# Gate and up matrices with eight neighbouring rows on one partition

**Profiler page.** One profiled execution on the slowest core, in us unless ns is written; L12 is line 12 of the kernel. 1 busy time (PEld: TensorE's weight loads), 2 busy tenths in 40 slices (PEclk: granted clock), 3 DMA queues, 4 the chain that ended last, 5 costly groups with the idle time before them and its releaser, 6 DMA issues.

```text
span 960.2 us, 11406 instructions
## 1 busy us (share of the span) xinstructions
PE 907.5 (95%) x4536; PEld 541.5 (56%) x4536; DVE 275.1 (29%) x735; ACT 181.0 (19%) x406; POOL 89.8 (9%) x77
## 2 busy tenths in 40 slices
PE   6999999998999999999899999999989999999993
PEld 5988858997474434444343776855644444434431
DVE  2455513456151111111111402433431111211114
ACT  2332121213021111111011112553201111101001
POOL 0020504542020000000000400000110000000001
PEclk9999999999999999999999999999999999999997
DMA  9933342002666979999999862202999799999981
GB/s 331 379 120 146 99 165 89 1 1 95 256 236 231 383 264 347 386 396 392 396 393 395 300 209 99 73 17 88 382 368 379 273 359 372 392 397 392 396 313 45
DMA packets 107801, 248.51 MB, mean 259 GB/s; under 512 B 4904, under 2 KB 5488, under 8 KB 107760
## 3 DMA queue, kind: packets, MB, share of 16 engines
q1 hardware_dynamic: 102768, 241.18, 68.1%
q0 software_dynamic: 1456, 5.26, 1.5%
q10 hardware_dynamic: 3536, 1.50, 0.6%
HBM read 246.87 MB, written 1.06 MB: 258 GB/s over the span
## 4 chain that ended last, share of the span: by engine, by line
PE 80%; DMA 11%; DVE 3%; SPq 3%; issue 2%; POOL 1%; ACT 0%; POOLq 0%; PEldq 0%; DVEq 0%
PE bank L824 19%; PE bank L550 15%; DMA ring<-in_moe_w_up 9%; PE bank L856 8%; PE bank L806 5%; PE bank L865 4%; PE bank L559 4%; PE bank L1035 3%; PE bank L762 3%; SPq L435 3%; PE bank L702 2%; PE bank L685 2%; PE bank L696 2%; PE bank L530 2%; PE bank L1023 1%
## 5 line engine op out<-in xcount | busy, mean ns | idle before, releaser
L824 PE MATMUL bank<-ring,arena 128*64 128x512 f32 x960 | 215.2, 602 | 13.4 <-DMA ring<-in_moe_w_up 13.4
L1081 ACT ACTIVATE arena<-bank 128x512 f32<-128x512 f32 (+4 forms) x148 | 72.6, 498 | 547.3 <-PE bank L824 232.6
L824 PEld LDWEIGHTS bank<-ring,arena 128*64 128x64 f32 x960 | 70.8, 138 | 147.6 <-issue 146.1
L550 PE MATMUL bank<-xT,ring 128*128 128x256 f32 x640 | 146.1, 385 | 1.6 <-DMA ring<-in_a_w_in 1.2
L550 PEld LDWEIGHTS bank<-xT,ring 128*128 128x128 f32 x640 | 120.8, 192 | 18.6 <-issue 1.5
L856 PE MATMUL bank<-ring,arena 128*64 128x512 f32 x448 | 101.7, 596 | 2.0 <-DVE arena L1710 2.0
L1864 POOL TENSOR_TENSOR xN<-xN,arena 128x512 f32<-128x512 f32 x14 | 19.9, 1434 | 589.0 <-DVE xN L1549 589.0
L1710 DVE COPY arena<-bank 64x512 f32<-64x512 f32 x32 | 22.2, 694 | 175.0 <-PE bank L856 175.0
L806 PEld LDWEIGHTS bank<-arena,xN 128*128 128x128 f32 x512 | 60.5, 192 | 8.3 <-issue 5.7
L856 PEld LDWEIGHTS bank<-ring,arena 128*64 128x64 f32 x448 | 31.2, 137 | 59.8 <-issue 56.0
L806 PE MATMUL bank<-arena,xN 128*128 128x128 f32 x512 | 62.5, 276 | 1.4 <-ACT arena L1081 1.4
(11 more groups left out here) (193 smaller groups left out, 830.9 us busy)
## 6 DMA issues: line engine op xcount, KB each, us to landing
ring<-in_moe_w_gate SPq DMA_DIRECT2D x30, 2048.0 KB, 15.0
ring<-in_moe_w_up SPq DMA_DIRECT2D x30, 2048.0 KB, 16.1
ring<-in_moe_w_down SPq DMA_DIRECT2D x28, 2048.0 KB, 17.3
ring<-in_a_w_in SPq DMA_DIRECT2D x8, 2048.0 KB, 21.1
ring<-in_b_w_kv SPq DMA_DIRECT2D x4, 2048.0 KB, 21.6
ring<-in_a_w_out SPq DMA_DIRECT2D x2, 2048.0 KB, 8.4
arena<-in_moe_w_gate SPq DMA_DIRECT2D x2, 2048.0 KB, 9.0
arena<-in_moe_w_up SPq DMA_DIRECT2D x2, 2048.0 KB, 15.8
```

What stands on the lines that cost most here:

```text
L550: last = pe.matmul(ps(name, i)[:, 0:T], slot(n)[:, kc, ct * P:(ct + 1) * P], xT[:, kc, :], start=kc == 0, stop=kc == KC - 1)
L824: last = pe.matmul(GU[par][64 * half:64 * half + 64, :], xeT[:, kc, par * CAP:(par + 1) * CAP], w[:, :, kc, 256 * half:256 * half + 256], ...
L1081: return act.activation(out_, in_, f, **kw)
```

**Starting point.**

- time, median of 3 runs: 964.09 us (961.38 to 965.13)
- span of the profiled execution: 960.2 us
- TensorE matmul busy: 907.5 us (95%)
- VectorE, ScalarE, GpSimd busy: 275.1, 181.0, 89.8 us
- DMA, mean over the span: 259 GB/s, 248.51 MB in 107801 packets
- TensorE idle until a load of an up matrix landed: 13.4 us, 6 times
- gather matmuls (L806), busy: 62.5 us of matmul, 60.5 us of weight load, 512 each

**Reference program.**

```python
def grouped_moe(x, router_w, router_b, w_gate, w_up, w_down):
    ...
    gate = jnp.sum(jax.nn.one_hot(expert_idx, N_EXPERTS, dtype=F32) * top_w[..., None], axis=-2)
    gate = gate.astype(x.dtype)
    y = jnp.zeros_like(x)
    for e in range(N_EXPERTS):
        h = jax.nn.silu(x @ w_gate[e]) * (x @ w_up[e])
        y = y + gate[..., e:e + 1] * (h @ w_down[e])
    return y
```

**Change tried.** The gate and up matrices are loaded with rows 8p to 8p + 7 on partition p, so that a partition takes one run of 16 KB. Step k of the contraction then takes feature 8p + k on partition p, and the gather reads as its stationary operand every eighth feature from k on. The down matrices are loaded as before (4 KB runs). The rare pass for more than 64 tokens of one expert is changed alike.

```diff
+        def whole_rows(w):
+            return w.rearrange("o (p k) n -> p (o k n)", p=P)
+
+        def one_in_eight(tt, kc):
+            return xN[:, tt, kc:D:KC]
...
             def expert_load(layer, n, e, part):
                 w = (moe_w_gate, moe_w_up, moe_w_down)[part]
+                if part < 2:
+                    sp.dma_start(ring[:, n % RING, :], whole_rows(w[layer, bass.ds(e, 1)])).then_inc(ring_loaded[n % RING], 16)
+                    return
                 src = w[layer, bass.ds(e, 1)].rearrange("o (k p) n -> p (o k) n", p=P)
-                dst = ring[:, n % RING, :].rearrange("p (k n) -> p k n", k=(KC, KC, FE // P)[part])
+                dst = ring[:, n % RING, :].rearrange("p (k n) -> p k n", k=FE // P)
                 sp.dma_start(dst, src).then_inc(ring_loaded[n % RING], 16)
...
                 def own_expert(part, at_, signal_):
                     w = (moe_w_gate, moe_w_up, moe_w_down)[part]
+                    if part < 2:
+                        sp.dma_start(ovw[:, at_, :], whole_rows(w[layer, OWN:OWN + 1])).then_inc(signal_, 16)
+                        return
...
                     for kc in range(4 * half, 4 * half + 4):
                         for tt in range(TT):
-                            last = pe.matmul(to[:, (kc % 4) * P:(kc % 4 + 1) * P], xN[:, tt, kc * P:(kc + 1) * P],
+                            last = pe.matmul(to[:, (kc % 4) * P:(kc % 4 + 1) * P], one_in_eight(tt, kc),
                                              Pb[:, tt, :], start=tt == 0, stop=tt == TT - 1)
```

More of the change, by code:

```diff
@@ L452, in own_expert @@
                     w = (moe_w_gate, moe_w_up, moe_w_down)[part]
-                    sp.dma_start(ovw[:, at_, :].rearrange("p (k n) -> p k n", k=(KC, KC, FE // P)[part]),
+                    if part < 2:
+                        sp.dma_start(ovw[:, at_, :], whole_rows(w[layer, OWN:OWN + 1])).then_inc(signal_, 16)
+                        return
+                    sp.dma_start(ovw[:, at_, :].rearrange("p (k n) -> p k n", k=FE // P),
                                  w[layer, OWN].rearrange("(k p) n -> p k n", p=P)).then_inc(signal_, 16)
@@ L919, in overflow @@
                                 for tt in range(TT):
-                                    last = pe.matmul(XG[:, kc * CAP:(kc + 1) * CAP], xN[:, tt, kc * P:(kc + 1) * P],
+                                    last = pe.matmul(XG[:, kc * CAP:(kc + 1) * CAP], one_in_eight(tt, kc),
                                                      Pb[:, tt, 0:CAP], start=tt == 0, stop=tt == TT - 1)
@@ L1251, in experts @@
                             act.wait_ge(s["o_done"], it + 1)
[L1252 to L1255, removed]
+                            act.dma_start(ovw[:, 0, :].rearrange("p (k n) -> p k n", k=FE // P),
+                                          moe_w_down[layer, bass.ds(ei, 1)].rearrange("o (k p) n -> p (o k) n", p=P))\
+                                .then_inc(s["o_loaded"], 16)
+                            for j, w in ((1, moe_w_gate), (2, moe_w_up)):
+                                act.dma_start(ovw[:, j, :], whole_rows(w[layer, bass.ds(ei, 1)])).then_inc(s["o_loaded"], 16)
                             act.wait_ge(s["o_gathered"], it + 1)
```

**Estimate beforehand.** Loads, a little slower than TensorE, were taken to bound the experts' stretch. About 6 us gained in each layer, plus most of the clock's fall, made about 14 us, giving 950 us, range 942 to 982.

**After the run.** Run time went up by 4.7%.

| | before | after |
|---|---|---|
| time, median of 4 runs each | 964.61 us | 1010.10 us (1007.89 to 1010.75) |
| ratio, with its 95% interval | | 1.047 (1.0449 to 1.0492) |
| span of the profiled execution | 960.2 us | 1008.2 us |
| DMA packets, bytes | 107801, 248.51 MB | 50457, 248.51 MB |
| TensorE matmul busy | 907.5 us | 970.2 us |

The account below looks back on a forecast made before the run.

Parts of the forecast that it names:

- The loads cost each layer about 8 us and the fall of the clock behind the wait some more, 18 us at most: Expert products of both layers: waiting for loads costs about 8 us a layer, clock about 2 more; faster loads bring some 18.
- Longer runs shorten the loads of a pair from 31.8 to about 30.5 us and bring 14 us, to 950 us: Expert weight loads: 16 KB runs make a pair 4 to 5% faster, about 6 us a layer plus most of the clock's fall.
- the 418: Expert weight loads: estimated GB/s for runs of 16 KB, by extending the line through the rates of shorter runs.
- the two rates given: Expert weight loads: about 392 GB/s for runs of 2 KB and 404 for runs of 4 KB.
- The weight load already fills the gather, and whatever the stride adds shows in full: Gather on TensorE: a matmul takes 112 ns, a router matmul's weight load 113, so any added weight-load time shows in full.
- I hold full speed for likelier: Gather on TensorE: the strided weight load probably runs at full speed, though no row shows one.
- The rival that was named: Gather: strided weight load takes twice as long, 3.6 us more a pair, about 1003 us; slower by over 0.5% given 0.28.

**Why the prediction was wrong.**

**The main cause.** With a stationary operand of 128 fp32 values per partition, one in every 32 bytes, a gather matmul takes 237 ns instead of 112: its weight load already filled its time, and this load now takes about twice as long. Over both layers that is 63 us more, against the 15.6 us that the faster loads bring. With the strided gather put alone into the kernel before, the kernel took 1010.0 us, the time of the whole change (1010.1); with the loads alone changed it took 947.4 us against 963.0 before. (Either of these two pairs wrong rows and features and shows the time alone.)

**Step by step.**

- *The loads cost each layer about 8 us and the fall of the clock behind the wait some more, 18 us at most*: held, for the second layer too, where the 8 us were taken over without a row (at TensorE's pace of the first layer its last expert would have started at 914.3 us, and it started at 922.4). With the loads alone changed, the time fell by 15.6 us. The idle time of the gate and up products behind loads fell from 13.4 to 1.3 us, and their busy time, which had held the slower clock, from 215.2 to 211.6 us; together these are 15.7 us.
- *Longer runs shorten the loads of a pair from 31.8 to about 30.5 us and bring 14 us, to 950 us*: right for the loads by themselves, with the rate taken a little low. The 30.5 us mean some 413 GB/s for the mix of gate, up and down matrices (the 418 were meant for runs of 16 KB alone, and the two rates given, 392 at 2 KB and 404 at 4 KB, lead to 413 or to 428, by the line that is drawn through them). With the loads alone changed, the mix moved 422 GB/s on average from 400 to 490 us and 428 in a saturated stretch, and the kernel took 947.4 us. One reason is the stretch of 404 GB/s for runs of 4 KB: with gate, up and down all in such runs 410 were measured on average. The Trainium skill, DMA: Bandwidth & Descriptors, section "Where 436 GB/s comes from", puts the ceiling of the memory's ports at 435.2 GB/s. The trace after the change comes up to that level but does not settle it: 10 us from 410 us on moved 435 GB/s and 10 us from 445 us on 440, both at a DMA share of 1.04. A share above 1 shows that these figures are good to a few per cent only.
- *The weight load already fills the gather, and whatever the stride adds shows in full*: held. Before, the router's matmuls, which stream only 16 columns behind the same weight load, took 113 ns each, and a gather matmul with its 128 columns 112. Streaming leaves room: the gate and up products, with 512 columns, took 6.87 / 32 = 215 ns, which gives 54 ns for 128 columns (an estimate).
- *"I hold full speed for likelier"*, said of the strided weight load: this is the step that failed. It had no row behind it, while the rows said what a miss would cost. What the runs showed in its place is a weight load of about twice the time: 237 ns a gather matmul. The rival that was named, twice the time for a weight load and 1003 us, is what happened, only somewhat stronger: 3.9 us more for a pair of experts instead of 3.6, and with the first gather 31.6 us for a layer instead of 28.

**Where the expected gain went.** The parts add up. The strided gather adds 4.0 us ahead of the first experts (7.88 instead of 3.84 us), 4.2 us in the first pair and 3.90 us in each of six more, 31.6 us in each of two layers and 63.2 in all; the gather's busy time rose by as much, from 62.5 to 125.7 us. On the kernel with the loads alone, 947.4 us, that gives 1010.6, and 1010.1 was measured. Two small terms nearly cancel: the 1.3 us of waits that the faster loads had left are gone too, and a fall of the clock costs 1.1 us (the down products' busy time, 101.7 and now 102.8 us). From 310 to 320 us, behind the first two strided gathers, the granted clock was 0.83, and the down products there took 4.05 us instead of 3.58 (4.25 in the second layer); with the loads alone changed the clock stayed at 1.00 there.

So the loads' 15.6 us are not lost on top of this; they are what the slower TensorE would no longer have waited for anyway. That is why the strided gather alone, with the old loads, takes just as long (1010.0): a pair takes 32.77 us on TensorE and about 31.8 us on the old loads, whose gate and up matrices come in runs of 2 KB. Before, 28.86 us on TensorE stood against those 31.8, and towards the end of each layer TensorE waited for loads; now loads wait for TensorE, and faster loads are worth nothing.

**What makes the stride dear.** The cost has its edge between 8 and 16 bytes. Where the rows lie two by two on a partition and the gather takes every second feature, a gather matmul took 118 ns; with four by four and every fourth feature it took 233, with every eighth 237. The Trainium skill, SBUF — State Buffer, section "Door 1: The DMA port swizzle", says that the memory has lines of 16 bytes, and that at least two accesses must fall on a line for full speed. The measurements agree with that: a step of 8 bytes leaves two values on a line, one of 16 bytes a single one. The next sentence of that section of the Trainium skill gives 4 fp32 values as the distance that one can stride for free. Here the measurement decides otherwise: with a step of 4, 233 ns were measured against 112, so of the steps that were run only that of 2 is nearly free for this operand. The lines themselves were not seen in any run; the edge was.

**Was it to be foreseen?** The edge was not to be read from the trace before, which has no strided weight load. But the price on either side of it was (950 or about 1003 us), and with nothing in the trace to tell them apart, a range up to 982 us and a chance of 0.28 for slower left out the case that the prediction itself had priced. The same note in the Trainium skill, SBUF — State Buffer, section "Door 1: The DMA port swizzle", which speaks of a penalty for each access to another line and of 4 fp32 values as free, would have leaned to the slower side for a step of 8; the size of the penalty, a factor of about 2, came from the runs.

**What to carry to other kernels.**

A layout that makes a load contiguous moves the stride to whoever reads the tile: before the change, look whether that reader is already the one that fills the time of its stage. Here half a step was the better bargain: two neighbouring rows on a partition made runs of 4 KB, 410 GB/s, and a gather at a step of 8 bytes, and the kernel took 951.7 us against 963.0 before, with all of the computation kept. And where two resources are nearly level (28.9 and 31.8 us for a pair of experts), speeding up the slower one pays only for the difference, and where the same change slows the other beyond it, the speed-up is worth nothing.

**What the runs showed that was not expected.**

- A load of 128 fp32 columns as stationary operand takes the same time for one value in 16 bytes as for one in 32, within 2% (233 and 237 ns a matmul). That is about twice the time of neighbouring values (112 ns); one value in 8 bytes takes 5% more than these (118 ns).
- The rate of saturated loads goes on rising with the run beyond 4 KB: 396 GB/s for the mix of 2 and 4 KB, 411 for 4 KB alone, 428 for the mix of 16 and 4 KB, each in one stretch at a DMA share of 1.03 to 1.04. The averages from 400 to 490 us are 394, 410 and 422 GB/s, the last at a share of 1.01.
